# Two changes of order in the end part of a streaming encoder layer: the last pooling product, and the copy of transposed h

**Profile.** How to read it: one execution, slowest core, us unless ns; L and a number is a source line. 1 busy time by engine, 2 the same in 40 slices (tenths; PEclk the granted TensorE clock), 3 DMA queues, 4 the chain that set the end, 5 groups by cost and what they waited for, 6 DMA issues and landing times.

```text
span 658.5 us, 10999 instructions; the slowest of 8 cores (655.1 to 658.5 us)
## 1 busy us (share of the span) xinstructions
PE 629.5 (96%) x3180; PEld 297.5 (45%) x3180; DVE 344.6 (52%) x590; ACT 345.8 (53%) x582; POOL 269.5 (41%) x322
## 2 busy tenths in 40 slices
PE   5899889999999999999999999999999999999993
PEld 4365434444444444444444444444444444444441
DVE  3477787544444555454445544454445444454554
ACT  4678634655554555555554555555555344444452
POOL 2157234533554336423653336323653236422443
PEclk8999989999999999999999999999999999999998
DMA  8999975743353455543354345554233222242122
GB/s 243 325 322 316 243 202 155 236 116 92 97 161 88 120 129 160 128 129 104 75 159 105 104 128 160 129 128 128 80 103 91 60 70 88 81 112 67 64 97 96
DMA packets 73129, 90.43 MB, mean 137 GB/s; under 512 B 52704, under 2 KB 53728, under 8 KB 73072
## 3 DMA queue, kind: packets, MB, share of 16 engines
q1 hardware_dynamic: 22288, 75.31, 34.3%
q10 hardware_dynamic: 49632, 12.33, 11.7%
q0 software_dynamic: 1152, 2.10, 1.9%
HBM read 62.02 MB, written 17.48 MB: 121 GB/s over the span
## 4 chain that ended last, share of the span: by engine, by line
PE 86%; DVE 4%; DMA 4%; issue 2%; ACT 2%; DVEq 0%; POOLq 0%; POOL 0%; SPq 0%; ACTq 0%
PE PB L426 45%; PE PB L520 17%; PE PB L513 17%; PE PB L528 4%; DMA xn<-xs 2%; DMA xn<-xp 1%; PE PB L478 1%; DMA hbT<-hb 1%; PE TR L454 1%; PE PB L488 1%; DVE wgb L1072 1%; DVE tA L961 0%; DVE tA L958 0%; ACT winA L768 0%; DVE yT L1006 0%
## 5 line engine op out<-in xcount | busy, mean ns | idle before, releaser
L426 PE MATMUL PB<-hnT,winA 128*128 128x512 bf16 x992 | 225.9, 381 | 3.2 <-DVE hnT L893 2.3
L1242 POOL TENSOR_TENSOR st<-st,nh 128x1 f32<-128x1 f32 x99 | 58.0, 585 | 258.6 <-DVE st L876 126.2
L426 PEld LDWEIGHTS PB<-hnT,winA 128*128 128x128 bf16 x992 | 97.1, 98 | 120.7 <-issue 6.6
L520 PE MATMUL PB<-wgb,hbT 128*128 128x512 bf16 x528 | 119.5, 379 | 2.4 <-DVE hbT L902 1.8
L426 PE MATMUL PB<-hnT,winB 128*128 128x512 bf16 x512 | 117.3, 382 | 0.0
L513 PE MATMUL PB<-woutb,yT 128*128 128x512 bf16 x512 | 115.7, 379 | 1.3 <-DVE yT L1006 1.2
L1326 POOL TENSOR_TENSOR xo<-xo,th 128x1024 f32<-128x1024 f32 x32 | 75.3, 2353 | 26.7 <-DVE th L916 26.7
L520 PEld LDWEIGHTS PB<-wgb,hbT 128*128 128x128 bf16 x528 | 51.3, 98 | 65.5 <-issue 4.7
L909 DVE TENSOR_TENSOR xo<-PB,xo 128x512 f32<-128x512 f32 x66 | 45.5, 691 | 62.0 <-PE PB L513 62.0
L513 PEld LDWEIGHTS PB<-woutb,yT 128*128 128x128 bf16 x512 | 49.9, 98 | 62.0 <-issue 1.9
L426 PEld LDWEIGHTS PB<-hnT,winB 128*128 128x128 bf16 x512 | 50.4, 99 | 60.6 <-issue 1.6
(11 more groups left out here) (125 smaller groups left out, 601.3 us busy)
## 6 DMA issues: line engine op xcount, KB each, us to landing
xn<-xp SPq DMA_DIRECT2D x32, 512.0 KB, 6.1
xo<-xp SPq DMA_DIRECT2D x32, 512.0 KB, 3.7
yp<-xo SPq DMA_DIRECT2D x31, 512.0 KB, 3.1
xo<-w_in SPq DMA_DIRECT2D x9, 512.0 KB, 12.8
pin<-ppT SPq DMA_DIRECT2D x8, 512.0 KB, 5.4
yT<-w_in SPq DMA_DIRECT2D x6, 512.0 KB, 10.8
xo<-w_gate SPq DMA_DIRECT2D x4, 512.0 KB, 15.2
woutb<-w_out POOLq DMA_DIRECT2D x8, 256.0 KB, 18.7
```

Of the source, the lines that this page charges most:

```text
L426: mm = e.matmul(dst[:, 0:n], lhsT=wts[:, c, k, r * 128:(r + 1) * 128], rhs=src[:, k, 0:n], start=(k == 0), stop=(k == 7))
L520: mm = e.matmul(b[:, :], lhsT=hbT[:, k, :], rhs=wgb[:, k, hf * 512:(hf + 1) * 512], start=(k == 0), stop=(k == 7))
L1242: e.tensor_tensor(out=col, in0=col, in1=nh[:, :], op=ALU.pow).then_inc(done, 1)
```

**Starting point.**

- time, median of 3 runs: 660.88 us (660.8 to 662.9)
- the profiled execution: its own time: 660.08 us
- its span on the slowest core (core 7): 658.5 us
- spans of the 8 cores: 655.1 to 658.5 us
- granted TensorE clock of the cores: 0.987 to 0.990
- TensorE busy: 629.5 us, 96%
- VectorE / ScalarE / GpSimd busy: 52% / 53% / 41%
- share of PE in the chain that ended last: 86%
- square of a block on ScalarE (L683), mean: 1057 ns
- PSUM to SBUF copy of hbT (L902), mean from 600 us on: 684 ns

**Computes.**

```python
hn = rmsnorm(h, g_mix);  proj = hn @ w_in            # 1024 -> 3072
hA, bA, cA, zA, vB, zB = split(proj)                  # 512 columns each
u  = cA * hA
yA = bA * (causal_conv3(u) + conv_b) * silu(zA)       # mixer A
pooled = trailing_mean(vB, windows 2/4/8/16) - vB     # mixer B, 4 groups of 128
yB = (pooled @ pool_w[g]) * pool_scale * silu(zB)
h  = h + concat[yA, yB] @ w_out                       # output projection
gate = sigmoid(rmsnorm(h, g_ple) @ w_ple_gate)
h  = h + (p @ w_ple) * gate
y  = rmsnorm(h, g_final)
```

**Patch.** The last unit's pooling product is taken out of its place behind `ple(27)` and put right behind `wout(28)`; its PSUM bank is listed in the new order. `mix_b(31)` moves up on VectorE, from behind `gate_ple(27)` to right behind `add_out(28)`. From n = 33 on, `copy_hbT` of block n-4 stands at n itself, ahead of `gate_ple` of the block before it, where it stood at the start of n+1, behind that `gate_ple`.

```diff
@@ the list of PSUM banks
+            if n == NU:
+                use_bank(("M", n - 1), (v_m, n))
...
-            if 4 <= n <= NU:
+            if 4 <= n < NU:
                 use_bank(("M", n - 1), (v_m, n))
@@ TensorE
                 elif n in w_at:
                     wout(w_at[n])
+                if n == NU:
+                    pool_mm(n - 1)
...
-                if 4 <= n <= NU:
+                if 4 <= n < NU:
                     pool_mm(n - 1)
@@ VectorE
             for n in range(NU, NALL - 1):
-                copy_hbT(w_at[n - 1])
+                if n <= NU + 1:
+                    copy_hbT(w_at[n - 1])
                 if n == NU:
                     stat2(w_at[n - 1])
                     pooled(n - 1)
                 add_out(w_at[n])
+                if n == NU:
+                    mix_b(n - 1)
                 if n > NU:
                     stat3(g_at[n - 1])
                     final(g_at[n - 1])
                 stat2(w_at[n])
+                if n > NU:
+                    copy_hbT(w_at[n])
                 gate_ple(g_at[n])
-                if n == NU:
-                    mix_b(n - 1)
-            copy_hbT(RL)
             gate_add_last(0)
             stat3(RL - 1)
             gate_add_last(1)
```

**Predicted.** TensorE was taken as the limit of the end part until the last gate product, GpSimd's sum then capping the gain; 1.2 + 0.4 = 1.6 us, from 660.9 to 659.3 us, 8 times in 10 between 658.3 and 660.6.

**Outcome.** About level: a run takes 0.31% less time than it did.

The changed kernel took 659.84 us against 661.85 us before (medians of 21 executions each). Some executions of either kernel were disturbed, with a lower clock on one die, and are left out of the ratio; it is 0.9969 with a 95% interval of 0.9959 to 0.9978, which is 1.5 to 2.7 us.

A forecast was written before the change was run, and what follows sets the result against it.

The forecast's parts named there:

- the first move: Pooling product and `mix_b(31)` about 4 us earlier, during block 27's gate product; everything behind moves 1.2 us forward.
- the second: Copy of hbT ahead of `gate_ple`: worth about 0.4 us, not 1.8; last block's second tanh at about 648.75 against 649.16.
- within 0.3%: Outcome of the measured time within 0.3% of the kernel before; chance 0.66, against 0.28 faster and 0.06 slower.
- The wait for yT: TensorE idle 1.22 us before block 29's output projection, for the last part of yT; claimed to vanish.
- The wait for hbT: TensorE idle 1.81 us before the last block's gate product; nearly vanishes, but first tanh stays near 647.0 behind GpSimd's sum.
- The push on the blocks between: The copy delays `gate_ple` by about 0.3 us; absorbed, as the cast of h ends 1.0 us before the transposes.
- The way to the other side: Copy delays `gate_ple` 1.5 us, TensorE stops 0.5 us in each of three blocks, tail 1.2 us later: about 662.

**Why the prediction was right, and which terms were too small.**

**The main cause.** The change makes the end part 1.89 us shorter, and this is the sum of two gains that do not depend on each other. The last unit's pooling product on TensorE and its mix on VectorE (`mix_b(31)`, which writes the last part of yT, the input of the output projection), moved alone, end TensorE's wait for that part; the last store is then issued 1.38 us earlier. The copies of transposed h into hbT, which the gate's product reads, moved alone, give 0.51 us. The time fell from 661.85 to 659.84 us, ratio 0.9969 (0.9959 to 0.9978). The forecast was 659.3 us, from 660.9, by 1.2 us for the first move and 0.4 us for the second: right in both mechanisms, and a little small in both sizes. By the chances, "within 0.3%" was the likeliest outcome; the measured 0.31% lies just past that bound, with an interval that reaches to both sides of it. That 659.3 came so near is in part luck: its start of 660.9, the median of 3 executions, was 1.0 us below the median of 21, and its gain of 1.6 us was 0.4 us below the measured 2.0, so the two errors partly cancel.

**The wait for yT: right, its size was off.** The prediction counted the 1.22 us for which the trace shows TensorE idle. From the start of the sample block's output projection to the start of the next block's, the kernel before took 9.81 us and the changed one 8.43 us, which is 1.38 us. The other 0.16 us lies in where the idle time starts to count. In the profile before, the transposes ahead of the wait start at 608.34 and have their modelled end at 608.95, 0.61 us later; in the changed kernel the projection starts 0.44 us behind the start of the same transposes (610.34 to 610.78), 0.17 us less: it overlaps what the row still counts as theirs, and the wait loses that overlap too. The Trainium skill says on the page "TensorE: Matmul & The Clock Gate", section "Step-by-step: what each phase is for", that the drain of one product overlaps the fill of the next; the trace agrees as far as these two lengths show it, but since the end in the row is modelled, it does not show the drain by itself. A wait is better read from start to start than from the idle column.

**It was the mix's place; the product alone gave nothing.** With the product alone moved up and the mix left behind `gate_ple`, TensorE waited 1.43 us for yT and the last store came 0.22 us later than before. On VectorE the mix stood behind a `gate_ple` that waits for products of TensorE which come later; that order held it, not the work itself (0.74 us). Whether the mix alone would have done was not run. An estimate from the kernel before says about half: the product in its old place ended at 608.50, a mix right behind it at 609.24, and the projection started 0.26 us behind the mix, so it would start at about 609.50 in place of 610.17, of the 1.38 us some 0.7.

**The wait for hbT: capped, as said, by the sum on GpSimd.** The prediction held that of the 1.81 us only about 0.4 would reach the end, because the first of the last block's two tanh halves (ScalarE) writes th, a buffer that GpSimd still reads for its sum of the block before (h plus the gated product). With the copies alone the gate product started 1.55 us earlier and the first tanh 0.04 us later, in the trace now released by the sum. (A wait of 0.26 us was left: in the changed kernel the product started 1.12 us behind the transposes' end, where the prediction took 0.86. Behind the sum's cap this changed nothing.) The second tanh gained 0.50 us: it had waited for the second half of the gate product, and now only for the first tanh and the square between them (1.62 us from tanh to tanh in place of 2.16). The forecast of 0.4 took this distance as about 1.75 us (647.0 to 648.75). When the last tanh of the changed kernel wrote into buffers of its own, so that it need not wait for the sum, the first tanh came 1.60 us and the last store 0.62 us earlier. This shows that the sum was the cap. Even then the sum kept about 0.4 us back: the second tanh started 4.59 us behind the last gate product, against 4.15 in the kernel before, because the square between the two halves waits for the sum as well.

**The push on the blocks between: absorbed, as said.** The prediction put the delay of `gate_ple` by the copy in front of it at 0.3 us and the slack of the cast of h ahead of the transposes at 1.0 us. It held that TensorE would therefore not stop in the blocks between. With both moves `gate_ple` of block 31 came 0.24 us later than with the mix and its product alone (41.38 against 41.14 us from the start of the end part). The last cast ended 0.78 us before the transposes started (1.01 before the change), and from 600 us on TensorE has no wait left but 0.26 us at the last gate product. The way to the other side, a delay of 1.5 us that stops TensorE in three blocks, did not occur.

**What stays open.** The time of the slowest core moves by more than these gains from one execution to the next (661.0 to 663.0 us over 15 of the kernel before), and in the profiles the cores reach the end part at moments 2.8 to 6.4 us apart; that the second causes the first is not shown. With the first move alone the time fell by 2.6 us, 1.2 us more than its end part; the mean span of the 8 cores fell by 1.5 us. The rest is not explained.

**What to carry to other kernels.**

An instruction that an engine takes in order behind a wait inherits that wait; when a late engine holds the limiting one up, look for what stands in front of the producer in its own list, move the producer up, and see that what feeds it is early enough. Here the feeding product, moved alone, gave nothing. Before a wait is counted as a gain, ask what would release its consumers next: here 1.55 us at TensorE became 0.50 us, because a buffer that two blocks share came free only 0.35 us before the start of the tanh that TensorE had released: the first tanh gained nothing, and the 0.50 us came from the second. Where the time is that of the slowest of several cores, compare lengths from a common instruction on the same core; they showed 0.5 us clearly, where the times scattered by some us.

**What the runs showed of the hardware.**

In every kernel of this study the last power on GpSimd (to the power of -0.5, 128x1) took 1.50 us. In the changed kernel it stands in the chain that ends last, and of the other eleven from 600 us on ten took 0.55 us and one 0.86. Timeline of core 1 of the changed kernel:

```profile
603.36 0.68 DVE L992 SCALAR_TENSOR_TENSOR tB<-sA,VP 128x512 bf16<-128x512 f32 x1
603.58 0.86 POOL L1248 TENSOR_TENSOR st<-st,nh 128x1 f32<-128x1 f32 x1 [3.42 <-DVE st L886]
...
650.12 0.69 DVE L928 SCALAR_TENSOR_TENSOR th<-th,PB 128x512 f32<-128x512 f32 x1
650.20 0.55 POOL L1248 TENSOR_TENSOR st<-st,nh 128x1 f32<-128x1 f32 x1 [2.70 <-DVE st L891]
...
652.71 1.28 DVE L943 SCALAR_TENSOR_TENSOR xo<-xo,st,gfin_sb 128x1024 f32<-128x1024 f32 x1
652.90 1.50 POOL L1248 TENSOR_TENSOR st<-st,nh 128x1 f32<-128x1 f32 x1 [2.15 <-DVE st L1238]
```

Both long powers began within a VectorE instruction that reads two tensors from SBUF (0.22 and 0.19 us behind its start), and both ended 0.40 to 0.41 us behind that instruction's end. The one at 650.20 also began within a VectorE instruction, 0.08 us behind its start, but that one reads one tensor from SBUF and one from PSUM (PB), and the power took 0.55 us. The Trainium skill says on the page "SBUF — State Buffer", section "Who interferes with whom", that a VectorE instruction with two SBUF inputs contends with a GpSimd instruction that reads SBUF, and that the order of issue decides which of the two blocks. The three rows agree with this. No run here moves the two instructions apart, so that the last power would take 0.95 us less without its neighbour is not shown.
